# Causal mask of the prompt attention: accumulated by TensorE instead of added by VectorE

## The edit

VectorE no longer adds the causal table to the diagonal block of the scores. TensorE adds it: after the score products of a map it multiplies the identity matrix (128x128, the stationary operand) with the causal table (128x128) and accumulates into the 128 columns of the diagonal block. The score product that covers these columns leaves the accumulation open for it.

```diff
@@ maxima (VectorE)
                         PSf[:, 0:2048].rearrange("p (m n) -> p m n", m=2)[:, a:a + k, 0:n]
-                    diag = scores[:, :, qi * P:n]
-                    in_turn(v.tensor_tensor(diag, diag, K("causal").unsqueeze(1).broadcast_to([P, k, P]), ALU.add))
                     top = small[:, 24 + 2 * s + a:24 + 2 * s + a + k]
                     in_turn(v.tensor_reduce(top, scores, AX, ALU.max))
@@ scores (TensorE)
                         b = score_at(step, m) + j
-                        last = mm(PSf[:, b:b + w], Q[q, h, qi * P:n], Kr[q, h, j:j + w],
-                                  start=True, stop=True)
+                        mm(PSf[:, b:b + w], Q[q, h, qi * P:n], Kr[q, h, j:j + w],
+                           start=True, stop=j + w < n)
+                    b = score_at(step, m) + qi * P
+                    last = mm(PSf[:, b:b + P], K("ident"), K("causal"), start=False, stop=True)
                 last.then_inc(ev["scores_done"], 1)
```

## The program it belongs to

```python
def diff_attn_core(q, k, v, q_pos, k_pos, lam):
    s = jnp.einsum("bqhd,bkhd->bhqk", q, k).astype(F32) * (DA_QK ** -0.5)
    s = jnp.where(k_pos[None, :] <= q_pos[:, None], s, -jnp.inf)
    p = jax.nn.softmax(s, axis=-1).reshape(b, DA_HEADS, 2, tq, tk)
    w = p[:, :, 0] - lam * p[:, :, 1]
    return jnp.einsum("bhqk,bkhd->bqhd", w.astype(v.dtype), v)
```

## Where the time went without the edit

| what | us |
|---|---|
| median of the timed runs | 2817.66 |
| profiled execution, its span | 2812.0 |
| TensorE matmul busy | 2688.0 (96%) |
| VectorE busy | 1372.7 (49%) |
| ScalarE busy | 659.3 (23%) |

### Profiler output for the unedited kernel

The page is one execution under the profiler, slowest core; times in us unless marked ns, Lnnn a source line. Parts: engine busy times, 40 slices in busy tenths (PEclk is TensorE's granted clock), DMA queues, the critical chain, the costliest instruction groups (busy, mean ns, idle before and its releaser), DMA issues.

```text
span 2812.0 us, 52032 instructions
## 1 busy us (share of the span) xinstructions
PE 2688.0 (96%) x21467; PEld 2549.3 (91%) x21467; DVE 1372.7 (49%) x1461; ACT 659.3 (23%) x1004; POOL 283.2 (10%) x262
## 2 busy tenths in 40 slices
PE   7999999999999999998777999989999999999998
PEld 6999999999999998998344899869999999999998
DVE  4332233223475588777766678675443322322334
ACT  5111111111321222332444223222221111110213
POOL 1000000000011123111100555220000000000000
PEclk8999999999999999999799899989999999999999
DMA  3111111111234435657855100043111111111112
GB/s 106 48 49 45 45 52 45 45 45 43 92 99 123 138 121 192 219 195 255 285 190 177 30 26 26 23 147 130 51 46 52 45 45 45 45 53 45 45 43 77
DMA packets 270207, 252.12 MB, mean 90 GB/s; under 512 B 20725, under 2 KB 216145, under 8 KB 269921
## 3 DMA queue, kind: packets, MB, share of 16 engines
q1 hardware_dynamic: 252960, 189.42, 21.9%
q0 software_dynamic: 16896, 60.40, 5.8%
q10 hardware_dynamic: 192, 0.07, 0.0%
HBM read 209.93 MB, written 39.90 MB: 89 GB/s over the span
## 4 chain that ended last, share of the span: by engine, by line
PE 87%; DVE 7%; SPq 1%; DMA 1%; issue 1%; ACT 1%; DVEq 0%; POOL 0%; ACTq 0%; POOLq 0%
PE ps L1792 74%; PE ps L2097 1%; PE ps L2112 1%; PE ps L1836 1%; PE ps L2117 1%; PE ps L2056 1%; SPq L559 1%; PE ps L1998 1%; SPq L560 1%; DMA q_rot<-q_save 1%; PE ps L2021 1%; PE ps L1955 1%; DMA value_ring<-in_cache_v 1%; PE ps L2144 1%; DVE kq_prod L1362 1%
## 5 line engine op out<-in xcount | busy, mean ns | idle before, releaser
L1792 PE MATMUL ps<-h_hi,w_hi 128*128 128x344 f32 x3072 | 990.0, 322 | 0.0
L1792 PE MATMUL ps<-h_lo,w_hi 128*128 128x344 f32 x3072 | 979.1, 319 | 0.0
L1792 PE MATMUL ps<-h_hi,w_lo 128*128 128x344 f32 x3072 | 978.9, 319 | 0.0
L1792 PEld LDWEIGHTS ps<-h_hi,w_hi 128*128 128x128 f32 x3072 | 576.5, 188 | 15.5 <-issue 14.8
L1792 PEld LDWEIGHTS ps<-h_lo,w_hi 128*128 128x128 f32 x3072 | 576.7, 188 | 2.1 <-issue 1.9
L1792 PEld LDWEIGHTS ps<-h_hi,w_lo 128*128 128x128 f32 x3072 | 576.6, 188 | 0.0
L1792 PE MATMUL ps<-ff_hi,w_hi 128*128 128x344 f32 x1056 | 337.1, 319 | 0.0
L1792 PE MATMUL ps<-ff_lo,w_hi 128*128 128x344 f32 x1056 | 336.6, 319 | 0.0
L1792 PE MATMUL ps<-ff_hi,w_lo 128*128 128x344 f32 x1056 | 336.2, 318 | 0.0
L845 ACT ACTIVATE w_hi<-w_stage 128x1024 fp32r<-128x1024 f32 x194 | 203.9, 1051 | 488.7 <-PE ps L1792 475.2
L1211 DVE TENSOR_TENSOR w_lo<-w_stage,w_hi 128x1024 fp32r<-128x1024 f32 x194 | 238.5, 1229 | 147.7 <-ACT w_hi L845 111.7
(11 more groups left out here) (410 smaller groups left out, 3235.1 us busy)
## 6 DMA issues: line engine op xcount, KB each, us to landing
w_stage<-in_ffn_up SPq DMA_DIRECT2D x176, 256.0 KB, 3.1
key_ring<-in_cache_k SPq DMA_DIRECT2D x128, 256.0 KB, 2.9
value_ring<-in_cache_v SPq DMA_DIRECT2D x128, 256.0 KB, 2.9
w_stage<-in_w_in SPq DMA_DIRECT2D x84, 256.0 KB, 3.3
w_stage<-in_ffn_down SPq DMA_DIRECT2D x80, 256.0 KB, 3.0
gate_save<-tmp POOLq DMA_DIRECT2D x16, 516.0 KB, 4.5
gate_ring<-gate_save POOLq DMA_DIRECT2D x16, 516.0 KB, 4.6
row_ring<-row_save SPq DMA_DIRECT2D x40, 128.0 KB, 3.0
```

The costliest lines, as they stand in the source:

```text
L1792: last = mm(dense[s][:, j], w[w0][:, k0 + k, :], r[:, k, j * CH:(j + 1) * CH], start=(k == 0 and n == 0), stop=(k == nk - 1 and n == 2))
```

## Measured

The kernel now needs 1.2% more time.

| | us, median | lowest to highest | runs |
|---|---|---|---|
| before | 2817.43 | 2812.34 to 2820.64 | 4 |
| after | 2849.33 | 2843.96 to 2857.62 | 4 |

The ratio of after to before is 1.0115, with a 95% interval of 1.0096 to 1.0135. The change costs 31.9 us. (A fourth run of the kernel before moved its median from 2817.66 to 2817.43 us.) A ratio here is not the quotient of the two medians and can differ from it in the third decimal. The profiled execution of after has a span of 2841.9 us, 29.9 us more than before's 2812.0 us.

What follows compares the result with a forecast made beforehand. The prediction took VectorE and TensorE together, neither alone, to bound the attention. A 2 us gain in steps 0 to 3, about 3.5 us loss in steps 4 to 15 and even late steps gave 2819 us, range 2809 to 2828 us.

Steps and rivals of the forecast that it cites:

- Both engines are nearly full in the attention, and neither alone sets the pace: Attention steps: at n = 384 VectorE has hardly a gap and TensorE waits only 0.19 us for weights before its transposes.
- VectorE loses about 16.5 us of busy time: Mask additions removed from VectorE: 32 of 0.30 us and 16 of 0.43 us, 16.5 us busy, about 20 us with gaps.
- TensorE gains 64 products of 0.256 us, 16.4 us in all: Mask products of 128x128x128 added to TensorE: 0.51 us a step, 16.4 us in all, more where the clock is at half.
- Steps 0 to 3 gain 2 us: First attention steps, where VectorE was taken to be the busier engine: 2 us of gain.
- steps 4 to 15 lose some 3.5 us: Attention steps where TensorE had 0.19 us of slack: 0.51 us more work loses some 0.3 us a step, about 3.5 us.
- the 16 late steps stay even: Late attention steps: one batch of value pages and narrower keys gain perhaps 0.3 us, two batches lose up to 0.5 us; even.
- VectorE's saving set against TensorE's addition gives +1.5 us: Whole kernel: the gains and losses of all attention steps sum to +1.5 us on 2817.66 us, forecast 2819 us.
- The range of 2809 to 2828 us: Whole kernel time around the forecast of 2819 us; the low end has 16 late steps gaining 0.6 us each.

## Afterwards

### Why the prediction was wrong

The main cause of the measured outcome: the change put a product of 128 rows between the score products of the two maps. Those products have 64 rows each, on different halves of the partitions, and ran at the same time before. After it they run one behind the other. In a step with 1024 keys the scores hold the chain of work (the work that ended last, followed back from what released it) for 4.66 us in place of 1.96 us. With the mask products moved behind both maps the kernel took 2815.23 us, with 2818.59 us for the kernel before beside it; with VectorE's mask kept and only a one-column product of 128 rows put between the maps it took 2849.8 us, the changed kernel's own time (2849.33 us).

Point by point:

- **Both engines are nearly full in the attention, and neither alone sets the pace.** The second half held, the first was too strong: between 1502 and 1548 us TensorE was busy for 33.45 of 46 us and VectorE for 28.37 us. And a third party shared the pace, the transfers of the value pages, which the prediction did not count as one. With no mask at all, some 17 us of VectorE's work less, the kernel took 2816.37 us against 2818.59 us (ratio 0.9997, 0.9986 to 1.0008): TensorE waited 3.4 us less for VectorE's weights and 5.1 us more for value pages.
- **VectorE loses about 16.5 us of busy time.** It lost 17.3 us. Right.
- **TensorE gains 64 products of 0.256 us, 16.4 us in all.** This is the step that failed, by what it left out. The products' own price was right: placed behind both maps they add 16.2 us to TensorE's busy time. In the place where the change has them they add 57.3 us, as some 41 us that had been shared by products running together come into the open. For a step with 1024 keys it put the scores 0.51 us later; they came 2.70 us later. The prediction took the score products as they stood in the trace, 1.99 us for eight, and never asked what the eight instructions would take if something stood between them. The trace of before had the answer: 16 instructions of 128 columns on all 128 rows (line 2056) took 2.05 us at full clock. Eight instructions of 512 columns have twice as many columns in all and would take about 4.1 us in turn (an estimate from that row, by columns), yet they took 1.99 us. Their form, 64 rows on either half, says with whom they shared the time. The Trainium skill's page "TensorE: Matmul & The Clock Gate", in the section "Part 3: Packing small matmuls — row/col tiling", has small products placed on different tiles of the array run concurrently in it, the tile matching the partitions where the operands start; this trace agrees, with the two starts at 1532.1 us.
- **Steps 0 to 3 gain 2 us, steps 4 to 15 lose some 3.5 us, the 16 late steps stay even.** Steps 0 to 3 lost 2.5 us, steps 4 to 15 lost 7.5 us and the late ones 20.7 us. Late steps make the scores one step ahead and nothing of a step can begin before its own, so most of the added 2.7 us at n = 1024 stands on the path: from one step's transposes to the next it took 8.43 us before (1509.85 to 1518.28) and 10.81 us after (1531.28 to 1542.09).
- **VectorE's saving set against TensorE's addition gives +1.5 us.** That sum is for a kernel that keeps the overlap. The one with the mask products behind both maps does, and it measured 3.4 us below the kernel before by the medians, with an interval of the ratio that reaches 1.0000. From the first transposes to the last ones it took 208.8 us against 207.4 us before, 1.4 us more. The sum lies near this, but its parts do not show: in the profiles (one of each) that kernel gained 0.6 us in steps 0 to 3 (2 us forecast), gained 0.2 us in steps 4 to 15 (3.5 us of loss forecast) and lost 2.2 us in the late ones (forecast even). So the nearness of the sum is in good part luck.
- **The range of 2809 to 2828 us.** It came from weighing VectorE's gain against the products' own price, and both were small. No term in it could reach 2849.33 us.

TensorE's busy time grew by 57.3 us and the kernel's time by 31.9 us. Most of the difference came out of waits that TensorE had before: in the attention it waited 19.0 us for VectorE's weights and 11.4 us for value pages before, 7.1 us and 2.1 us after.

### What to carry to other kernels

Before putting an instruction between two others on TensorE, look whether those two overlap. Compare products by their columns: here eight instructions of 512 columns on 64 rows took 1.99 us, no longer than 16 of 128 columns on all rows (2.05 us) with half as many columns in all, so the 64-row ones ran side by side. Count times mean above the busy time does not show it, as the full-height products had that too (288 times 306 ns against 45.0 us). One full-height product between such a pair, even of one column, made them run in turn. Put full-height products behind such a pair, not into it. And work taken from an engine that shares the pace with two others (here TensorE and the value pages' transfers) can be worth nothing, as 17 us of VectorE's busy time were here.

### What the runs showed of the hardware

- Products on different halves of the rows overlap across several instructions of program order. With four instructions of the first map ahead of it in the program, a one-column product of the other half started 0.01 us after the first score instruction (1532.69 and 1532.68 us). The Trainium skill says on "TensorE: Matmul & The Clock Gate", section "Step-by-step: what each phase is for", "The MATMULs themselves stay in program order"; the trace of this case shows another order between the halves, and the measurement decides.
- What parts them is a product that needs the rows of both: one column of 128 rows between the two maps cost 31 us over 32 places (2849.8 us against 2818.59 us), one column of 64 rows in the same place cost nothing (2815.5 us against 2821.44 us). "TensorEngine Tiling (Array Packing)" of the Trainium skill, section "Key Properties", states: "Changing tiling mode (not just tile) drains the TensorE". The runs agree with it, but do not tell such a drain from a product that waits for its rows to come free.
- Two mask products directly behind one another held the chain for 0.64 us, one between score products for 0.42 us, both at full clock.
